# Reordered work around the vector engine, the gate load in two halves and the last tile's linears in a fused hybrid decoder layer

## The diff under test

On DVE, the first pooled result of a tile comes ahead of the conv results and the others between the residuals (tiles 2 to 7); in tile 2 the row statistics of x come behind the gating. On PE, the gate rows come behind u, and six of the eight parts of the modulation come ahead of the first tile's transposes, with 14 filler matmuls for 9. The gate's columns are loaded in two halves, the second just ahead of `wout`; DVE folds six slices and POOL two. In the last tile ACT issues four of the eight transfers back to channels, and the linears come one output projection earlier.

```diff
@@ -73,9 +73,9 @@
             order += [("ah", 0, j) for j in range(4)]
         else:
             order += [("pw", b, j) for j in range(4)] + [("gl", b, j) for j in range(4)]
+        order += [("u", k, j) for j in range(4)]
         if k == 1:
             order += [("gate", 0, 0), ("gate", 0, 1)]
-        order += [("u", k, j) for j in range(4)]
         if k == 0:
             order += [("uh", 0, j) for j in range(4)]
             order += [("za", k, j) for j in range(4)] + [("cv", k, j) for j in range(4)]
@@ -91,10 +91,9 @@
                 order += [("op", b, i) for i in range(mid, 8)]
             else:
                 order += [("st", k, 0)] + [("za", k, j) for j in range(4)]
-                order += [("zb", k, j) for j in range(4)]
-                order += [("op", b, i) for i in range(4, 6)]
+                order += [("zb", k, j) for j in range(4)] + [("op", b, 4)]
                 order += [("pw", k, j) for j in range(4)] + [("gl", k, j) for j in range(4)]
-                order += [("op", b, i) for i in range(6, 8)]
+                order += [("op", b, i) for i in range(5, 8)]
                 order += [("op", k, i) for i in range(8)]
     return order
 
@@ -310,7 +309,7 @@
 
             def to_channels(k):
                 e.wait_ge(S["cnorm"], k + 1)
-                for q in range(NPH):
+                for q in range(NPH if k < NT - 1 else NPH // 2):
                     e.dma_start(out=cnb[:, q].rearrange("p j t -> p (j t)"),
                                 in_=cbf[NC16 * q:NC16 * (q + 1)].rearrange("p (g j) t -> p g (j t)", j=4)
                                 ).then_inc(S["d_cn"], 16)
@@ -470,8 +469,8 @@
                     e.wait_ge(S["yb"], 4 * b + 4)
                     e.wait_ge(S["ya"], 4 * b + 4)
                     if b == 0:
-                        e.wait_ge(S["fold"], 4)
-                        e.wait_ge(S["foldp"], 4)
+                        e.wait_ge(S["fold"], 6)
+                        e.wait_ge(S["foldp"], 2)
                         e.wait_ge(S["bprow"], 2)
                 bk = take("op", b, i)
                 for kc in range(8):
@@ -485,6 +484,7 @@
             def gate_rows():
                 e.wait_ge(S["rep"], 8)
                 e.wait_ge(S["d_wg"], 16)
+                e.wait_ge(S["d_wg2"], 16)
                 for h in range(2):
                     bk = take("gate", 0, h)
                     for kc in range(8):
@@ -499,22 +499,26 @@
                 ins = e.transpose(out=bk[:, c * HL:(c + 1) * HL], in_=xnh[:, c * 128:(c + 1) * 128],
                                   identity=ident[0:HL, 0:HL])
             ins.then_inc(S["trh"], 1)
+
+            def mod_rows(kc):
+                e.wait_ge(S["d_wa%d" % kc], 16)
+                for j in range(16):
+                    ins = e.matmul(bank("mod", 0, 0)[:, j:j + 1], lhsT=wa[kc][:, j * 128:(j + 1) * 128],
+                                   rhs=siluc16[:, kc:kc + 1], start=False, stop=(kc == 7 and j == 15))
+                return ins
+
+            e.wait_ge(S["siluc"], 2)
+            e.wait_ge(S["init"], 5)
+            e.matmul(bank("mod", 0, 0)[:, 0:16], lhsT=ident[:], rhs=zcol[:], start=True, stop=False)
+            for kc in range(6):
+                mod_rows(kc)
             for q in range(4):
                 transposes(0, q)
-
-            e.wait_ge(S["siluc"], 2)
-            bk = take("mod", 0, 0)
-            e.wait_ge(S["init"], 5)
-            e.matmul(bk[:, 0:16], lhsT=ident[:], rhs=zcol[:], start=True, stop=False)
-            for kc in range(8):
-                e.wait_ge(S["d_wa%d" % kc], 16)
-                for j in range(16):
-                    ins = e.matmul(bk[:, j:j + 1], lhsT=wa[kc][:, j * 128:(j + 1) * 128],
-                                   rhs=siluc16[:, kc:kc + 1], start=False, stop=(kc == 7 and j == 15))
-            ins.then_inc(S["mod"], 1)
+            mod_rows(6)
+            mod_rows(7).then_inc(S["mod"], 1)
 
             wide = onesbf[:].unsqueeze(1).broadcast_to([128, 4, 128])
-            for n in range(9):
+            for n in range(14):
                 e.matmul(bank("sig", 0, 0)[:].rearrange("p (a b) -> p a b", b=128), lhsT=ident[:], rhs=wide,
                          start=True, stop=True)
 
@@ -551,10 +555,10 @@
                 pointwise(b)
                 for g in range(4):
                     group_linear(b, g)
+                for j in range(4):
+                    in_proj("u", k, j, j)
                 if k == 1:
                     gate_rows()
-                for j in range(4):
-                    in_proj("u", k, j, j)
                 for i in range(4):
                     conv(k, i)
                 mid = 4 if k > 1 else 0
@@ -572,12 +576,11 @@
                     for i in range(mid, 8):
                         out_proj(b, i)
                 else:
-                    for i in range(4, 6):
-                        out_proj(b, i)
+                    out_proj(b, 4)
                     pointwise(k)
                     for g in range(4):
                         group_linear(k, g)
-                    for i in range(6, 8):
+                    for i in range(5, 8):
                         out_proj(b, i)
                     for i in range(8):
                         out_proj(k, i)
@@ -772,13 +775,21 @@
                     if more:
                         h_out(k + 1, 2 * j)
                         h_out(k + 1, 2 * j + 1)
+                if not more:
+                    e.wait_ge(S["cnorm"], k + 1)
+                    for q in range(NPH // 2, NPH):
+                        e.dma_start(out=cnb[:, q].rearrange("p j t -> p (j t)"),
+                                    in_=cbf[NC16 * q:NC16 * (q + 1)].rearrange("p (g j) t -> p g (j t)", j=4)
+                                    ).then_inc(S["d_cn"], 16)
+                    final(4 * b)
+                    final(4 * b + 1)
                 zb_out(k, 0)
                 if more:
                     std_c(k)
                 for j in range(1, 4):
                     zb_out(k, j)
                 mid = k > 1
-                if mid:
+                if mid and more:
                     final(4 * b)
                     final(4 * b + 1)
                 for j in range(4):
@@ -1026,12 +1037,14 @@
                 b = k - 1
                 nx = 1 + 4 * (k + 1)
                 more = k + 1 < NT
-                if more:
-                    stats_x(nx)
-                    stats_x(nx + 1)
-                    stats_x(nx + 2)
+                if more and k != 2:
+                    for s in range(3):
+                        stats_x(nx + s)
                 for j in range(4):
                     glu(k, j)
+                if k == 2:
+                    for s in range(3):
+                        stats_x(nx + s)
                 for mo in range(4):
                     yb_out(b, mo)
                 for g in range(4):
@@ -1054,28 +1067,43 @@
                     for kc in range(4):
                         e.scalar_tensor_tensor(out=wout[:, kc, :], in0=wout[:, kc, :], scalar=col(C_LS + kc),
                                                in1=gate, op0=ALU.mult, op1=ALU.mult).then_inc(S["fold"], 1)
+                    for kc in range(4, 6):
+                        e.tensor_tensor(out=wout[:, kc, :], in0=wout[:, kc, :], in1=gate,
+                                        op=ALU.mult).then_inc(S["fold"], 1)
+                if k == 1:
+                    for i in range(4):
+                        conv_out(k, i)
+                    pooled_out(k, 0)
+                    conv_norm(k)
+                    for g in range(1, 4):
+                        pooled_out(k, g)
+                else:
+                    pooled_out(k, 0)
+                    for i in range(4):
+                        conv_out(k, i)
+                    pooled_out(k, 1)
+                    residual(b, 0)
+                    residual(b, 1)
+                    pooled_out(k, 2)
+                    residual(b, 2)
+                    residual(b, 3)
+                    if more:
+                        pooled_out(k, 3)
+                    conv_norm(k)
+                    if not more:
+                        pooled_out(k, 3)
                 mid = 4 if k > 1 else 0
-                for i in range(4):
-                    conv_out(k, i)
-                pooled_out(k, 0)
-                for i in range(mid):
-                    residual(b, i)
-                pooled_out(k, 1)
-                pooled_out(k, 2)
-                conv_norm(k)
-                pooled_out(k, 3)
                 if more:
                     for i in range(mid, 8):
                         residual(b, i)
                 else:
-                    for i in range(4, 6):
-                        residual(b, i)
+                    residual(b, 4)
                     for mo in range(4):
                         yb_out(k, mo)
                     for g in range(4):
                         ya_out(k, g)
-                    residual(b, 6)
```

(17 more changed lines are left out.)

## The computation

```python
def reference(x, c, w_ada, b_ada, w_in, b_in, w_pool, b_pool, ls_pool, w_dw, b_dw,
              ln_conv_g, ln_conv_b, w_pw, b_pw, w_out, b_out, ln_post_g, ln_post_b):
    mod = jax.nn.silu(c) @ w_ada + b_ada                       # (4, 3 * 1024)
    shift, scale, gate = jnp.split(mod, 3, axis=-1)
    h = layer_norm(x) * (1.0 + scale[:, None, :]) + shift[:, None, :]
    proj = h @ w_in + b_in                                     # (4, 8192, 2560)
    u_a, z_a, glu_b, z_b = ...                                 # 512, 512, 1024, 512 columns
    pooled = causal_multiscale_pool(u_a)                       # windows 2, 4, 8, 16, minus u_a
    y_a = jnp.einsum("bsgc,gcd->bsgd", pooled, w_pool) + b_pool
    y_a = y_a.reshape(...) * ls_pool * jax.nn.silu(z_a)
    v = glu_b[..., :512] * jax.nn.sigmoid(glu_b[..., 512:])
    v = causal_depthwise_conv(v, w_dw, b_dw)                   # width 31
    v = jax.nn.silu(layer_norm(v) * ln_conv_g + ln_conv_b)
    y_b = (v @ w_pw + b_pw) * jax.nn.silu(z_b)
    y = jnp.concatenate([y_a, y_b], axis=-1) @ w_out + b_out
    return layer_norm(2 ** 0.25 * x + gate[:, None, :] * y) * ln_post_g + ln_post_b
```

## Where the time went without the edit

| what | before |
|---|---|
| time, median of 3 runs | 586.1 us (585.69 to 586.61) |
| the profiled execution's own time, and the span of its slowest core | 588.63 us, 587.1 us |
| PE, DVE, ACT, POOL busy | 88%, 63%, 50%, 58% |
| chain that ended last: PE, DMA, POOL, DVE, issue | 65%, 10%, 8%, 6%, 6% |
| PE's waits in all: xn at the start; v; lnv of the last tile; sig of tile 1 | 38.0, 5.6, 5.6, 2.9 us |
| PE busy, and granted clock: 115 to 125 us; 125 to 145; 145 to 160 | 7.09 of 10 us, 0.83; 17.53 of 20, 0.91; 15.00 of 15, 1.00 |
| the same, 525 to 541 us; 541 to 556; 556 to 573 | 15.91 of 16 us, 1.00; 9.49 of 15, 0.77; 16.76 of 17, 1.00 |
| transfer of the gate's columns, issued at 79.07 us, to landing | 32.9 us |
| 32 matmuls of 128x512 at clock 1.00; the 160 of one conv; 16 of the pointwise | 6.91 us; 4.74 us; 3.45 us |
| DVE's four fold operations, from 137.75 us | 4.85 us |

### Profiler output for the unedited kernel

The page is one execution under the profiler, slowest core; times in us unless marked ns, Lnnn a source line. Parts: engine busy times, 40 slices in busy tenths (PEclk is TensorE's granted clock), DMA queues, the critical chain, the costliest instruction groups (busy, mean ns, idle before and its releaser), DMA issues.

```text
span 587.1 us, 12738 instructions; the slowest of 8 cores (580.7 to 587.1 us)
## 1 busy us (share of the span) xinstructions
PE 517.5 (88%) x4130; PEld 269.9 (46%) x4130; DVE 369.5 (63%) x552; ACT 294.4 (50%) x393; POOL 339.3 (58%) x361
## 2 busy tenths in 40 slices
PE   0039998898999899999999999999999999998790
PEld 0034465346544455446544654465446544653340
DVE  2668645388289465676577558655765483557477
ACT  2342177454645438642965386446655565206240
POOL 7000032739758826882688467854785479338585
PEclk9997998988999999999999999999999999999795
DMA  8999999499521493349333943396238421652113
GB/s 142 191 176 153 193 228 202 96 178 212 226 36 62 124 240 120 76 140 229 133 73 114 218 175 73 96 199 211 37 115 190 132 37 73 188 210 37 73 67 148
DMA packets 68177, 82.51 MB, mean 141 GB/s; under 512 B 29937, under 2 KB 52081, under 8 KB 67986
## 3 DMA queue, kind: packets, MB, share of 16 engines
q1 hardware_dynamic: 58226, 66.03, 41.7%
q0 software_dynamic: 9888, 15.66, 17.6%
HBM read 64.57 MB, written 16.78 MB: 139 GB/s over the span
## 4 chain that ended last, share of the span: by engine, by line
PE 65%; DMA 10%; POOL 8%; DVE 6%; issue 6%; SPq 3%; ACT 2%; DVEq 0%; POOLq 0%; ACTq 0%
PE pF L411 33%; PE pF L480 16%; PE pF L433 6%; PE pF L456 4%; DMA wout<-w_out 3%; DMA ubuf<-wtab 2%; POOL wout L1238 2%; PE pF L482 2%; DMA v<-vsrc 2%; DMA xin<-x 2%; SPq L308 2%; SPq L314 1%; DVE arena L905 1%; POOL scr L1142 1%; PE pF L445 1%
## 5 line engine op out<-in xcount | busy, mean ns | idle before, releaser
L411 PE MATMUL pF<-hT,win 128*128 128x512 bf16 x1280 | 283.6, 381 | 0.7 <-DVE hT L991 0.7
L411 PEld LDWEIGHTS pF<-hT,win 128*128 128x128 bf16 x1280 | 125.1, 98 | 150.7 <-issue 4.4
L480 PE MATMUL pF<-wout,arena 128*128 128x512 bf16 x448 | 105.8, 379 | 0.0
L1142 POOL TENSOR_TENSOR scr<-ubuf 128x527 f32<-128x527 f32 x32 | 34.0, 1063 | 97.2 <-DVE arena L880 82.9
L1171 POOL TENSOR_TENSOR fball<-fball,gpbt 128x1024 f32<-128x1024 f32 x28 | 65.9, 2355 | 4.0
L480 PEld LDWEIGHTS pF<-wout,arena 128*128 128x128 bf16 x448 | 43.4, 98 | 51.4
L1169 POOL TENSOR_TENSOR fball<-fball,gpbt 128x1024 f32<-128x1024 f32 x28 | 66.0, 2357 | 1.7 <-ACT fball L669 1.4
L669 ACT ACTIVATE fball<-fball,fstat 128x1024 f32<-128x1024 f32 x28 | 34.6, 1239 | 45.0 <-POOL fstat L1131 45.0
L598 ACT ACTIVATE xn<-xin,lstat 128x1024 bf16<-128x1024 f32 x32 | 39.4, 1241 | 32.1 <-POOL lstat L1121 32.0
L880 DVE SCALAR_TENSOR_TENSOR arena<-scr,ubuf 128x512 bf16<-128x512 f32 x32 | 22.0, 688 | 49.2 <-POOL scr L1150 31.1
L840 DVE SCALAR_TENSOR_TENSOR vsrc<-pF,colt,arena 128x512 bf16<-128x512 f32 x32 | 35.9, 1139 | 26.5 <-PE pF L411 26.5
(11 more groups left out here) (131 smaller groups left out, 665.9 us busy)
## 6 DMA issues: line engine op xcount, KB each, us to landing
xin<-x SPq DMA_DIRECT2D x35, 512.0 KB, 8.0
fball<-x SPq DMA_DIRECT2D x28, 512.0 KB, 5.4
y<-fball SPq DMA_DIRECT2D x28, 512.0 KB, 2.8
win<-w_in POOLq DMA_DIRECT2D x5, 1024.0 KB, 52.5
v<-vsrc SPq DMA_DIRECT2D x64, 68.0 KB, 2.7
arena<-arena SPq DMA_DIRECT2D x64, 64.0 KB, 2.4
wout<-w_ada POOLq DMA_DIRECT2D x4, 512.0 KB, 17.9
arena<-w_ada POOLq DMA_DIRECT2D x4, 512.0 KB, 30.4
```

The lines of the kernel that those rows point to most:

```text
L411: ins = e.matmul(bk[:], lhsT=win[:, kc, m * 128:(m + 1) * 128], rhs=hT[k % 2][:, kc, :], start=(kc == 0), stop=(kc == 7))
L480: e.matmul(bk[:], lhsT=lhs, rhs=wout[:, kc, h * 512:(h + 1) * 512], start=(kc == 0), stop=False)
L1142: ins = e.tensor_tensor(out=a[:, 1:W], in0=src[:, 1:W], in1=src[:, 0:W - 1], op=ALU.add)
```

## Measured

The edit cost 2.2% of the run time.

The changed kernel takes 599.03 us (median of 4 runs, 596.43 to 600.70), the kernel before, run beside it, 586.14 us (median of 4): 1.0216 of it, interval 1.0178 to 1.0254. The change costs 12.9 us. In some executions a die's cores run at a lower granted clock and the time is 3% or more longer; the times given are medians of all runs of a kernel, the ratios and intervals leave such executions out. The profiled execution took 598.88 us, its slowest core's span is 597.3 us against 587.1 us.

The account below looks back on a forecast made before the run. The prediction took PE to bound the kernel from tile 2 on, about 61 us a tile, with gains only where PE waits. Its terms summed as 586.1 - 0.7 + 4.5 - 3.9 - 4.0 = 582.0 us, range 576 to 587.5.

Parts of the forecast that it names:

- From tile 2 on PE is the limit: From tile 2 on, PE's matmuls run with hardly a gap, about 61 us a tile; moving pooled results there gains nothing itself.
- The start: Before the first projection (48.76 us): its weights' transfer, not the modulation, sets the time; perhaps 0.7 us gained by an earlier clock.
- The linears of tile 0 no longer wait: In tile 1, half the gate's transfer leaves the time before conv 0's return: 2.91 us of wait and 1.66 us by clock saved.
- The price: Tile 1: 2 MB ahead of wout land it 9 us later, fold ends near 151 us, PE stalls 6 us; tile loses 4.5 us.
- it partly stays: In tile 1, PE's wait for v, 2.47 us before the change, was to remain in part.
- In tile 2 the gating no longer waits for the statistics: Tile 2: gating freed from x's statistics; the conv's wait, about 2.2 us, and low clock (6.42 against 4.74 us) go: 3.9 us gained.
- In the last tile the linears start sooner: Last tile: linears start near 542 instead of 546.51 us; 4.0 us gained, passed on by the final rows on DVE and POOL.
- The strongest way to slower: Tile 1: wout lands near 150 us, PE stalls some 12 us at the statistics, kernel takes 588 us; slower overall given 0.18.

## Looking back

### Why the prediction was wrong

The forecast was 582.0 us, faster; the kernel takes 599.03 us, slower by 12.9 us. The main cause, worth 13.9 us, lies in tile 1 and is two things together: the second half of the gate's columns, queued ahead of the output weights, and DVE's new order, in which the norm of the conv stands ahead of three pooled results. With both put back and all else of the change kept, the kernel took 585.08 us, 0.9971 of before; with the load alone put back 590.57 us, with the order alone 591.77 us. That the last tile gave nothing has a third cause: there one output projection, with its residual, moved behind the linears costs 7.7 us. With it alone put back the kernel took 591.30 us.

Point by point:

- *From tile 2 on PE is the limit and moving pooled results changes nothing.* Right from tile 3 on: the conv of tile 7 begins 244.0 us after that of tile 3 in both kernels. But I took the move to be free in tile 1 as well, where it differs: there the norm of the conv went in front of three pooled results, a move I gave no term of its own, and I did not ask what POOL would wait for.
- *The start, set by a weight transfer and not by the modulation, gains 0.7 us.* The gain was near, the reason wrong for the kernel before: on its slowest core PE's last wait ahead of the first projection, 0.72 us, ended with DVE's modulated input. The modulation, moved forward, gave the gain, and only then does the transfer set the start: the first projection begins at 47.56 instead of 48.76 us, after a wait of 3.01 us for that transfer, and the conv of tile 0 1.5 us sooner in the mean.
- *The linears of tile 0 no longer wait.* Right: they wait 0.16 instead of 2.91 us, and their 16 matmuls take 3.61 instead of 5.11 us. Half the gate load, out of the way, did bring the conv's results back sooner: with the load in one piece again, in the kernel with the load and DVE's order put back, the wait is 4.4 us on the slowest core.
- *The price is a wout some 9 us late, a fold ended near 151 us and a stall of 6 us at the statistics; 4.5 us lost in all.* The sum came out near by luck: the first output projection of tile 0 is 4.1 us later in the mean, where the start and this step together made 3.8 us in the forecast, but the terms were others. wout landed at 139 us, 4.4 us later, and the fold ended near 150.8 us only because DVE's four operations, released together with POOL's, took 9.53 instead of 4.85 us. PE had no stall at the statistics of the conv; it had spent the time before, waiting 7.43 us for the conv's input v. Before, this wait was 2.47 us, and I had said that it partly stays. That v's transfer would be slowed by the load queued ahead of wout was the term I left out. The transfer of v, issued 2.9 us sooner, took a median of 14.1 us from issue to landing instead of 8.6 us; with the gate's columns in one load at the old place it took 9.9 us on the same core. The Trainium skill, in "DMA: Bandwidth & Descriptors", section "Issuing engines are not separate DMA queues", says that transfers started by SyncE and by GpSimd run on the same 16 engines and interleave. By that rule v's transfer, which SyncE starts, shares the engines with what GpSimd has queued; the trace agrees, with these 14.1 us against 8.6.
- *In tile 2 the gating no longer waits for the statistics, 3.9 us gained.* This is the step that failed most. The gating had not waited for the statistics' result: in the kernel before it began without a wait and ended at 190.08 us, and v's transfer was issued 3.8 us later, behind a load of x that waits for the first normalised x (192.05 us). Of the conv itself the forecast came true, with no wait and 4.90 instead of 6.42 us on the slowest core, but only since PE comes to it late. From the first output projection of tile 0 to the conv of tile 3 the change loses another 4.5 us in the mean, 8.4 us away from the forecast. Two things were missed. DVE reaches tile 2 10.2 us late in the mean, since in tile 1 each pooled result releases POOL's next window sum; with three of them behind the norm (itself waiting 6.74 us for ACT) POOL idled 12.52 us, the residuals began at 179.61 us, and PE then waited 2.46 us for their banks and 4.70 us for the pointwise results, with 32 matmuls taking 9.85 instead of 6.91 us behind that. With the old order alone put back the first of these waits was gone and the second 2.5 us. And the gating was not what held the transfer: the normalised x that the load of x ahead of it waits for comes from the first of the very statistics that were moved behind the gating. In the changed kernel the gating ended at 198.01 us, the transfer was issued at 203.72 us. With the statistics put back alone the gating ended 3.0 us later in the mean and the transfer was issued at the same time (201.5 against 201.4 us); the kernel took 597.95 us, so with DVE late their place is worth some 1 us at most. What it is worth with DVE in time was not run.
- *In the last tile the linears start sooner, 4.0 us gained, which the final rows on DVE and POOL pass on.* The first half was right: from the conv of tile 7 the linears start 5.3 us and PE ends 4.1 us sooner. The second half was the error: the stretch from there to the end is 78.4 us in the mean, 78.2 before. Residual 5, the read of output projection 5, went behind the linears and all eight of their results on DVE; POOL, in program order, waited 12.83 us for the statistic from it, with five affine steps of 4.8 us behind the wait where there were four. With the projection back in place the stretch is 70.3 us and the kernel 591.30 us: the rest of the change in this tile gains 7.9 us, twice the forecast. POOL's own new order at the end was not it: with that put back alone the stretch is 77.5 us. The projection had been moved to bring the linears forward, but they wait for their input anyway, and it fits into that wait.
- *The strongest way to slower was a wout near 150 us, 588 us.* It named the right cause in part, the load queued ahead of wout, and the wrong victim: wout landed at 139 us, PE had no stall at the statistics, and v's transfer, the fold and DVE's order made the loss.

### What to carry to other kernels

Before an operation is moved on an in-order engine, write down who waits for its result, not only whom it waits for: here a pooled result released a window sum three times over, and a residual released five affine steps. A transfer on the critical path can pay for a load that another engine has queued: here 2 MB more took v's transfer from 8.6 to 14.1 us, so ask of a load that is split what else is under way where its second half goes. An operation of PE that fits into a wait of PE costs nothing where it is; here moving one projection of 1.9 us behind such a wait cost 7.7 us, with all that hung on its result. And a transfer can be held by what stands ahead of it on the engine that issues it: here v's was issued 5.7 us after its data was ready.

### What the runs showed of the hardware that was not expected

Which of DVE and POOL starts first goes with how long each needs for the same fold. On all eight cores before, POOL began about 3.1 us ahead, and DVE's four operations took 4.85 or 4.86 us. With both released by one transfer, on all eight cores of the changed kernel, they took 9.53 to 9.55 us and POOL's two 5.21 or 5.22 us. With one gate load POOL was again 3.1 us ahead on all eight, and DVE's four took 4.85 or 4.86 us, while POOL's two took 12.27 or 12.28 us. Even among the cores of one run, in the kernel with the old order alone, the one core on which POOL began first had 4.85 us on DVE and 11.85 us on POOL, and the other seven 9.54 or 9.55 us and 5.21 or 5.22 us. The Trainium skill, "SBUF — State Buffer", section "Who interferes with whom", says that issue order decides which of the two blocks, since they share a pair of ports. The trace agrees that order decides; but the engine held up through DVE's six operations was POOL, which had started first: its second operation took 10.17 us (core 5, one gate load), against 2.14 us for its first.
